# Start of an eight-core mixer kernel: pre_norm row spread by TensorE, earlier u and c weights, pool weights in two pieces, fewer halo columns

## What was changed

1. **Gain row.** LX of tile 0 starts with a 4 KB load of one row of pre_norm[0] into one partition (grow_of, in the storage of og). A new stage GB multiplies it on TensorE by a row of 128 ones, both float32, into banks 5 and 6 (two matmuls of 512 columns, one partition deep); VectorE copies both to gpre. XT of layer 0 waits for these copies (g_copied). The 512 KB load is gone. par is loaded behind tile 0's x.
2. **Order of the start.** The u and c weights are issued on GpSimd before the first PR, as soon as part 1 of x has landed; the h weights behind PR of part 0. All four PQ, PR, XT of tile 0 stand before the transposes. Ones stages: 20 at the start, 40 behind GB, then 8, 12, 10, 4 (before 8, 10, 10, 6). Transposes of tile 1 come behind c, h and z of tile 0's block 0 instead of behind u, c and h. The first u projection takes the first 288 columns once parts 0 to 2 are there, and then the 128 of part 3.
3. **Pool weights.** Their layout is [128, 8, 128]. The first 128x128 (32 KB in SBUF) is loaded ahead of the zb, z and b weights, the other seven behind the weights of block 1.
4. **Halo columns.** For the first tile of a layer, c and h are projected, copied and multiplied from first_out - 2 on: 14 columns fewer.
5. **End.** With no blocks left, OX stands directly behind OR instead of behind one more OM.

```diff
-            due.append([3 if blocks_left else 2, ("OX",) + part])
+            due.append([3 if blocks_left else 1, ("OX",) + part])
...
+    def first_block():
+
+        group(("BU", 0, 0, 0))
+        put(("PQ", 0, 2, 1), ("PR", 0, 2, 1))
+        group(("AC", 0, 0, 0))
+        put(("TR", 0, 0, 1))
+        group(("AH", 0, 0, 0))
+        put(("XT", 0, 2, 1), ("TR", 0, 1, 1), ("AT", 0, 0, 0))
+        group(("BZ", 0, 0, 0))
+        group(("AZ", 0, 0, 0))
+        put(("TR", 0, 2, 1), *[("UH",) + b for b in following.pop(0)])
+        group(("BP", 0, 0, 0))
+        group(("AB", 0, 0, 0))
+
     put(("LX", 0, 0, 0), ("LX", 0, 0, 1), ("UH",) + blocks[0])
+    put(("WM", 0, 20, 0), ("GB", 0, 0, 0), ("LQ", 0, Q_U, 0), ("LQ", 0, Q_C, 0))
     early(1, 0)
+    put(("WM", 0, 40, 0))
     early(0, 0)
-    put(("LQ", 0, Q_U, 0), ("LQ", 0, Q_C, 0))
+    put(("LQ", 0, Q_H, 0))
     early(2, 0)
...
+    early(3, 0)
+    put(("TR", 0, 1, 0), ("WM", 0, 8, 0), ("TR", 0, 0, 0), ("WM", 0, 12, 0), ("TR", 0, 2, 0), ("WM", 0, 10, 0))
+    put(("TR", 0, 3, 0), ("WM", 0, 4, 0))
+    put(("LP", 0, 0, 0), ("LQ", 0, Q_ZB, 0), ("LQ", 0, Q_Z, 0), ("LQ", 0, Q_B, 0))
+    early(0, 1)
+    put(("LW", 0, 1, 0))
+    early(1, 1)
+    due.append([5, ("LP", 0, 1, 0)])
+    due.append([5, ("LW", 0, 2, 0)])
+    due.append([7, ("LW", 0, 3, 0)])
+    due.append([9, ("LO", 0, 0, 0)])
+    due.append([12, ("LO", 0, 1, 0)])
...
+        def first_conv(l, i):
+
+            return first_out(l, i) - CH if i == 0 else 0
...
+                        if i == 0:
+                            e.dma_start(out=grow_of, in_=gains[0, 0, 0:1, :]).then_inc(d_grow, 16)
...
+                    f = {Q_U: first_in, Q_C: first_conv, Q_H: first_conv}.get(q, first_out)(l, i)
+                    if q == Q_U and (l, j, i) == (0, 0, 0):
+                        last = PARTS[i][-1][0]
+                        for k in range(KC):
+                            e.matmul(b[:, f:last], lhsT=win_sb[j][:, q, k, :], rhs=xs_of(l, i)[:, k, f:last],
+                                     start=(k == 0), stop=(k == KC - 1))
+                        wait_part(l, len(PARTS[i]) - 1, i)
+                        f = last
...
+                    elif kind == "GB":
+                        e.wait_ge(d_grow, 16)
+                        e.wait_ge(one_set, 1)
+                        for h in range(2):
+                            e.matmul(banks[5 + h][:, :], lhsT=one_of, rhs=grow_of[:, HALF * h:HALF * h + HALF],
+                                     start=True, stop=True).then_inc(g_spread, 1)
...
+                    if kind == "GB":
+                        for h in range(2):
+                            e.wait_ge(g_spread, h + 1)
+                            e.tensor_copy(out=gpre_sb[:, HALF * h:HALF * h + HALF],
+                                          in_=banks[5 + h][:, :]).then_inc(g_copied, 1)
...
                     if kind == "LQ":
+                        if b == Q_U:
+                            e.wait_ge(d_x[0][1], 16)
                         e.dma_start(out=win_sb[0][:, b, :, :], in_=w_in[0, 0, :, b, :, :]).then_inc(d_w0[b], 16)
-                        if b == Q_B:
-                            e.dma_start(out=wpool_sb[:],
-                                        in_=w_pool.rearrange("l c g d -> c l g d")).then_inc(d_wpool, 16)
+                    elif kind == "LP":
+                        at = slice(1, DEPTH * NJ) if b else slice(0, 1)
+                        e.dma_start(out=wpool_sb[:, at, :], in_=w_pool[:, at, :]).then_inc(d_wpool[b], 16)
```

More of the change, by code:

```diff
@@ L193, in plan_stages @@
     for j in range(NJ):
-        block(0, j, 0, [], third[j - 2] if j >= 2 else [])
+        if j == 0:
+            first_block()
+        else:
+            block(0, j, 0, [], third[j - 2] if j >= 2 else [])
         block(0, j, 1, out[0:4] if j == NJ - 1 else [], third[2] if j == NJ - 1 else [], first=True)
@@ L320, in build_nc @@
         d_wout = [sem(f"d_wout{h}") for h in range(2)]
-        d_wpool = sem("d_wpool")
+        d_wpool = [sem(f"d_wpool{n}") for n in range(2)]
         d_par = sem("d_par")
+        d_grow = sem("d_grow")
+        g_spread = sem("g_spread")
+        g_copied = sem("g_copied")
         d_gpre = sem("d_gpre")
@@ L459, in _ @@
                             e.dma_start(out=x_of(p, i), in_=x_in[at:at + PARTS[i][p][1], :]).then_inc(d_x[i][p], 16)
-                            if i == 0 and p == 1:
-                                e.dma_start(out=gpre_sb[:], in_=gains[0, 0, :, :]).then_inc(d_gpre, 16)
-                        if i == 1:
+                        if i == 0:
                             e.dma_start(out=par_sb[:], in_=par[:, :]).then_inc(d_par, 16)
@@ L502, in weights, with wait_part @@
                         e.wait_ge(d_wb[j], 16 * (l + (j > 0)))
[L504 to L510, removed]
+                def wait_part(l, p, i):
+                    if by_pe(l, i):
+                        e.wait_ge(xs_copied, nTR[("TR", l, p, i)])
+                    else:
+                        e.wait_ge(*turn_of(("XT", l, p, i)))
                 def project(s, q):
@@ L515, in project @@
                     if j == first and q == Q_U:
-                        wait_xs(l, i)
+                        for p in range(len(PARTS[i]) - ((l, j, i) == (0, 0, 0))):
+                            wait_part(l, p, i)
                     weights(l, j, q)
@@ L559, in _ @@
                         w = WIDTHS[i]
-                        e.wait_ge(d_wpool, 16)
+                        e.wait_ge(d_wpool[min(l * NJ + b, 1)], 16)
                         e.wait_ge(pb_done, n)
-                        e.matmul(bank[:, fo:w], lhsT=wpool_sb[:, l, b, :], rhs=pb_sb[n % 2][:, fo:w], start=True,
+                        e.matmul(bank[:, fo:w], lhsT=wpool_sb[:, l * NJ + b, :], rhs=pb_sb[n % 2][:, fo:w], start=True,
                                  stop=True).then_inc(group_done, 1)
@@ L613, in _ @@
                             e.wait_ge(ya_done, n - 2)
-                        e.activation(out=c_sb[n % 2][:, fi:w], in_=bank_of(s)[:, fi:w],
+                        e.activation(out=c_sb[n % 2][:, fc:w], in_=bank_of(s)[:, fc:w],
                                      func=AF.Copy).then_inc(c_copied, 1)
@@ L674, in _ @@
                         e.wait_ge(pre_rstd, q)
-                        e.wait_ge(d_gpre, 16 * (l + 1))
+                        if l == 0:
+                            e.wait_ge(g_copied, 2)
+                        else:
+                            e.wait_ge(d_gpre, 16)
                         if n > 2:
@@ L946 @@
     w_in, w_out = _lay_w_in(w_in), _lay_w_out(w_out)
-    w_pool = np.ascontiguousarray(np.asarray(w_pool, np.float32).transpose(0, 2, 1, 3))
+    w_pool = np.ascontiguousarray(np.asarray(w_pool, np.float32).transpose(2, 0, 1, 3)).reshape(128, DEPTH * NJ, 128)
     gains = _lay_gains(np.asarray(pre_norm, np.float32), np.asarray(post_norm, np.float32))
```

34 lines of the change are left out of this document (12 added, 22 removed).

## The program it belongs to

```
hn = rmsnorm(x, pre_norm[l])
proj = hn @ w_in[l]                    # b, c, h, z (512 each), u, zb (512 each)
y_a = b * causal_conv3(c * h) * silu(z)
y_b = (trailing mean of u over 2, 4, 8 or 16 tokens, minus u) @ w_pool[l, g] * scale * silu(zb)
out = concat(y_a, y_b) @ w_out[l]
x = x + rmsnorm(out, post_norm[l])
```

## The kernel as it stood

| | us |
|---|---|
| median of 3 runs | 489.75 (489.08 to 492.31) |
| the profiled execution, its own time | 488.96 |
| its span on core 6, the slowest | 487.4 |
| spans of the eight cores | 484.6 to 487.4 |
| TensorE busy (matmuls) on core 6 | 465.5, 96% of the span |
| VectorE, ScalarE, GpSimd busy | 328.8, 193.4, 187.4 |

### Its profile

One profiled execution on the slowest core, in us unless ns is written; L12 is line 12 of the kernel. 1 busy time (PEld: TensorE's weight loads), 2 busy tenths in 40 slices (PEclk: granted clock), 3 DMA queues, 4 the chain that ended last, 5 costly groups with the idle time before them and its releaser, 6 DMA issues.

```text
span 487.4 us, 9483 instructions; the slowest of 8 cores (484.6 to 487.4 us)
## 1 busy us (share of the span) xinstructions
PE 465.5 (96%) x2545; PEld 251.5 (52%) x2578; DVE 328.8 (67%) x490; ACT 193.4 (40%) x416; POOL 187.4 (38%) x348
## 2 busy tenths in 40 slices
PE   1789999999999999999999999999999999999995
PEld 1555555555554444555555555555555444455552
DVE  1445577876866666877677768768667568666756
ACT  4643333353434333453343344434344333333334
POOL 2832233554424533353244336425543443222110
PEclk9999999999999999999999999999999999999999
DMA  7999995392300002015889568122221032101114
GB/s 220 193 167 168 216 206 80 75 260 34 33 14 22 2 22 66 0 29 96 140 138 157 101 120 123 63 66 66 86 67 45 22 67 65 44 1 46 44 44 172
DMA packets 37043, 43.58 MB, mean 89 GB/s; under 512 B 28896, under 2 KB 29152, under 8 KB 35584
## 3 DMA queue, kind: packets, MB, share of 16 engines
q0 software_dynamic: 3728, 17.04, 21.8%
q1 hardware_dynamic: 33264, 25.95, 20.6%
HBM read 44.75 MB, written 8.39 MB: 109 GB/s over the span
## 4 chain that ended last, share of the span: by engine, by line
PE 89%; DMA 4%; issue 2%; POOL 2%; DVE 2%; ACT 1%; DVEq 0%; SPq 0%; ACTq 0%; POOLq 0%
PE bank L522 65%; PE bank L581 22%; DMA wpool<-w_pool 2%; PE bank L562 1%; DMA xh_sb<-x_in 1%; POOL pre L817 1%; POOL win L797 1%; POOL pre L820 1%; DVE x_sb L779 0%; DVE s L726 0%; ACT squares L649 0%; DVE og L766 0%; ACT L658 0%; ACT squares L602 0%; ACT c L621 0%
## 5 line engine op out<-in xcount | busy, mean ns | idle before, releaser
L522 PE MATMUL bank<-xs,win 128*128 128x384 bf16 (+3 forms) x1912 | 352.5, 339 | 1.5 <-DMA win<-w_in 1.1
L522 PEld LDWEIGHTS bank<-xs,win 128*128 128x128 bf16 x1920 | 188.0, 98 | 153.7 <-issue 3.6
L581 PE MATMUL bank<-wout,y 128*128 128x512 bf16 (+1 forms) x503 | 118.2, 379 | 1.3
L867 POOL TENSOR_TENSOR y<-c,sz 128x384 bf16<-128x384 f32 (+2 forms) x40 | 43.1, 1078 | 161.9 <-DVE c L709 147.9
L766 DVE TENSOR_TENSOR og<-bank,gpost 128x512 f32<-128x512 f32 (+1 forms) x66 | 45.3, 688 | 56.1 <-ACT squares L649 55.2
L581 PEld LDWEIGHTS bank<-wout,y 128*128 128x128 bf16 (+1 forms) x528 | 51.5, 98 | 57.9 <-issue 0.3
L649 ACT ACTIVATE squares<-bank 128x512 bf16<-128x512 f32 (+1 forms) x66 | 39.2, 594 | 90.6 <-PE bank L581 90.4
L621 ACT ACTIVATE c<-ch,par_sb 128x384 f32<-128x384 f32 (+2 forms) x40 | 29.2, 729 | 113.1 <-DVE ch L691 113.1
L702 DVE SCALAR_TENSOR_TENSOR c<-ch,par_sb,c 128x384 f32<-128x384 f32 (+2 forms) x80 | 51.5, 644 | 21.6 <-ACT c L621 17.5
L678 DVE SCALAR_TENSOR_TENSOR xt<-x_sb,pre,gpre 128x1024 bf16<-128x1024 f32 x32 | 41.0, 1281 | 14.4 <-POOL pre L820 14.3
L726 DVE TENSOR_TENSOR s<-u 128x384 f32<-128x384 f32 (+11 forms) x40 | 26.6, 665 | 29.2 <-ACT u L631 29.2
(11 more groups left out here) (43 smaller groups left out, 197.1 us busy)
## 6 DMA issues: line engine op xcount, KB each, us to landing
x_sb<-x_in SPq DMA_DIRECT2D x16, 512.0 KB, 11.6
o<-x_sb SPq DMA_DIRECT2D x15, 512.0 KB, 2.6
win<-w_in POOLq DMA_DIRECT2D x7, 1024.0 KB, 13.4
wout<-w_out POOLq DMA_DIRECT2D x4, 1024.0 KB, 30.0
win<-w_in POOLq DMA_DIRECT2D x7, 512.0 KB, 7.5
win<-w_in POOLq DMA_DIRECT2D x6, 256.0 KB, 10.1
gpre<-gains SPq DMA_DIRECT2D x2, 512.0 KB, 5.3
gpost<-gains SPq DMA_DIRECT2D x2, 512.0 KB, 18.6
```

Source lines behind the costliest of these rows:

```text
L522: mm = e.matmul(b[:, f:w], lhsT=win_sb[j][:, q, k, :], rhs=xs_of(l, i)[:, k, f:w], start=(k == 0), stop=(k == KC - 1))
L581: mm = e.matmul(bank[0:rows, :], lhsT=y_of(l, i)[:, k, at:at + rows], rhs=wout_sb[:, h, k, :], start=(k == order[0]), stop=(k == order[-1]))
L867: e.tensor_tensor(out=y_of(l, i)[:, b, fo:w], in0=c_sb[n % 2][:, fo:w], in1=sz_sb[z % 3][:, fo:w], op=ALU.mult).then_inc(ya_done, 1)
```

## A guess before measuring

The prediction took the sum of DMA bytes ahead of block 0's weights to bound the start, and TensorE the rest. Weights -4.05, halo -0.67 and end -0.25 sum to -4.97 us: 484.5 us forecast from 489.45, range 482.3 to 487.5.

## On the chip

Faster: a run takes 0.65% less time than it did.

The changed kernel takes 487.06 us (median of 10 runs, 486.7 to 488.06) against 489.88 before (10 runs). The ratio is 0.9935 with a 95% interval of 0.9916 to 0.9954. The two medians differ by 2.8 us and the ratio stands for 3.2; forecast were 5.0. The time lies in the range, near its upper end of 487.5, and within 1% of before.

A forecast was written before the change was run, and what follows sets the result against it.

The forecast's parts named there:

- The bound of the kernel before: Start: full DMA engines and the pool weights' landing hold TensorE until 32.17 us; after that TensorE is full.
- Weights, -4.05 us: Start: with fewer bytes ahead of its weights, b of block 0 starts at about 28.45 us instead of 32.50.
- the prediction's own sign: Pool matmul BP before b of block 0: at 28 to 28.5 us if right; the prediction fails beyond 30.
- rivals with much smaller gains: Start: late first block at lower clock, 485.3 us, chance 0.20; fixed spacing of weight landings, 486.4 us, chance 0.10.
- The other sign: First u projection: before 17 us, queues alternate; at 18 or later with 2.93 us for eight matmuls, late block.
- The paragraph on the cover: TensorE's work ahead of b of block 0 takes 8.4 us and fits if u starts by 20.0 us.
- the rival of the late, cold first block: Block 0: u weights land at 18.2 us, TensorE idles, then half pace; b at 29.3, 485.3 us, chance 0.20.
- The order of the queues: 11 to 15 us: q1 alone moved 1.29 MB in 94% of the time, with no row of q0 found.
- Gain row: Start: saves 1.8 us of DMA time; two float32 matmuls take 3.6 us, first XT at about 8.7, covered.
- Next load: c of block 1: weights land at 38.3 us, wanted at 39.1, so it holds by 0.8 us.
- Halo columns, -0.67: First tile of both layers, c and h: 1568 fewer columns where TensorE is full save 0.67 us.
- End, -0.25: Kernel end: OX directly behind its root lets the last og start earlier, saving 0.25 us; bounds 0 and -0.3.

The follow-up runs named there:

- experiment 11: Kernel before with only the 14 halo columns cut and 156 ones matmuls instead of 34 ahead of the first projection; median 489.66 us, ratio 1.0004.
- again: Changed kernel with no further edit, run once more on a second chip; median 486.88 us, ratio to before 0.9964.
- experiment 5: The same run as again: changed kernel with no further edit, on a second chip; median 486.88 us, ratio to before 0.9964.
- experiment 6: Changed kernel with 44 more ones matmuls between the first u and c projections; median 485.65 us, ratio to before 0.9946.
- experiment 7: Changed kernel with the three x loads of tile 1 held until the c weights had landed; median 492.24 us, ratio to before 1.0077.
- u_order: Changed kernel with u and c weights issued behind PR of parts 1 and 0, h behind part 2, as before; median 486.89 us, ratio to before 0.9933.
- x1_mid: Changed kernel with tile 1's x held until the u weights landed and its transposes one or two projections later; median 490.54 us, ratio to before 1.0028.
- Experiment 8: Changed kernel with block 1's weights issued behind z of block 0's stages instead of ahead of them; median 489.75 us, ratio to before 1.0017.
- experiment 1: Changed kernel with the 14 halo columns of c and h put back; median 487.34 us, ratio to before 0.9956.

## Looking back

### Why the prediction came out as it did

*The bound of the kernel before* was read rightly: pool weights set BP on seven of the eight cores, 0.24 us behind their landing (experiment 11 holds TensorE's pace against it, and BP stays with them), and from there TensorE is full.

*Weights, -4.05 us.* This is the step that failed. It said that b of block 0 starts when its weights land, and that these land 1.6 us earlier, by the bytes taken away. By the prediction's own sign it fails if BP stays beyond 30, and BP of core 6 came at 30.98, not at 28 to 28.5. That the time still lies in the range is luck for the mechanism: the range had been drawn to take in rivals with much smaller gains. The other sign, u before 17 us or at 18 and later, came out between the two: u started at 17.75, at full pace.

b no longer waited for its weights. The paragraph on the cover allowed TensorE 8.4 us between u and b and asked only that u start by 20.0. It never timed the c weights. They land at 21.2 to 21.7 us, and c starts at 21.35 in the mean (again). BP comes 6.9 us behind it at full pace and 8.2 at half pace (cores 4 and 3 of experiment 5), so not before 28.3 or 29.5 us. Even a landing of b at 26.9 would not have been seen. This is the rival of the late, cold first block, with c in the place of u; it gave 485.3. Experiments 5 and 6 show its second half, the pace; experiment 7 shows the first, c behind tile 1's x; experiments 7 and 10 also show that this bound could not be bought off by these two orders, as tile 1's x is wanted right behind. Two bounds stand close to it: z's weights, which held two cores of the first profile, and x of tile 1, which held seven with the gain load back.

The landing of b is less clear than its wait. On core 6 it did not move (30.0 against 29.87), and the means of eight cores are 28.9 in the first profile of the changed kernel and 28.5 before. But six other profiles with the same loads ahead of b have it at 27.6 to 27.9, and b_fill, with the loads of before, at 29.2. With the gain load back it lands at 29.1, 1.5 us later than in again, where 1.8 was priced, and it lands within 0.6 us of the same time in whichever order x, u and c are loaded (u_order, x1_mid and, in the mean of cores between 22.8 and 30.2, x1_late). So the sum of bytes describes this landing fairly; it is not what sets b's start. The scatter from one profile to the next is as large as the gain in question. Experiment 8 adds that a load behind b may cost it up to 0.9 us. Why was not tried.

A second error of the same term is its base. The prediction priced core 6 from 32.50. Six of the others had b between 30.7 and 31.2. Landings scatter by more than a microsecond from core to core and run to run; a saving on the worst core of one execution is partly its luck.

*The order of the queues.* From q1 alone in 11 to 15 us the prediction took that q0 is hardly served before x is done. The rows after show otherwise. Weights issued at 5.83 have their first packets in 10 to 11 us (first fence), and before, issued at 11.09, in 15 to 16 us (second):

```profile
q1 hardware_dynamic: 148, 0.28, 92.9%
q0 software_dynamic: 5, 0.01, 11.1%
```

```profile
q0 software_dynamic: 14, 0.03, 32.4%
```

Over 4 us pass between issue and first packet in either kernel; then the queues share, 52.6% and 50.8% of the engines' time. The Trainium skill (DMA: Bandwidth & Descriptors, Queues, rings and completion order) has each DMA engine go round between the queues with work for it. The trace agrees, by these two shares. So an early issue takes from x of tile 1 what it gives to u: its last load lands at 21.4 us (again), and at 17.5 with the late issue (u_order). c is behind the sum of both and lands at 21.2 or 21.3 either way.

*Gain row.* The float32 matmuls took 3.8 us for the two, 3.6 assumed; the first XT came at 8.97, 8.7 forecast; the x chain was ready at 17.65, about 17 forecast. All of it was hidden, as said, though behind c's weights and not b's.

*Next load.* c of block 1 waited for nothing: its weights land at 39.4 on core 6, and it is wanted 10.7 us behind b, at 41.8.

*Halo columns, -0.67:* 0.6 (454.6 against 455.2, and experiment 1). The block of the first tile takes 8.13 us, 8.14 forecast. *End, -0.25:* 0.04 to 0.07. VectorE was taken away as the last bound, but the squares were 0.2 us behind it: the term took og to start 0.03 us behind the sum of squares, and it needs 0.23.

Put back one at a time, and held against the changed kernel on another chip, the parts cost 1.2 (gain row), 0.5 (pool split), 0.7 (halo) and -0.15 us (order) of the mean span, in all 2.2, near the 2.24 of the whole. Each has a standard error of 0.1 to 0.25 us, and the ones matmuls and the places of the transposes were never put back, so that the sum comes out so well is partly chance. The chances of 0.47 and 0.48 for faster and within 1% stood on a forecast on the border; the interval is on the side of within 1%.

### What to carry to other kernels

Where a stretch is bound by transfers, time each landing against the first instruction that wants it, in order, and put the compute chain behind each; a sum of bytes up to the last one finds a bound only if no earlier load is late, so make that sum for each load. Two queues that share the DMA engines stretch each other, so an earlier issue of one load may move nothing and a held back one may only move the wait. Read a start from all cores, as one core's landings are off by more than the gain in question.

### What the runs showed of the hardware

- In the start some 4.4 us lay between the issue of a weight load on GpSimd and its first packet, in both kernels.
- After a wait of about 2.5 us the same projection ran at full pace on some cores (1.52 us) and at half pace on others (2.84 us), in one execution; with 44 ones matmuls in the wait no core was at 0.995 or less over its span in five executions (40 spans), against 18 of 40 without, and they were worth 0.9 us on the slowest core.
- A float32 matmul of 512 columns, one partition deep, has two rows in the profile and took 1.9 us next to bf16 ones of 0.88 ns a column.
- BP to end, some 455 us, repeats within 0.3 us over the cores of the changed kernel and of both its profiled executions, while BP itself lay anywhere from 28.0 to 30.9 us.
